# Two transformer blocks on one core: the low weight halves of the query stage move from GpSimd to VectorE, with steps around them reordered

### What is the reference?

```
z = (x * (1 + scale) + shift) @ w_in + b_in            # scale, shift from silu(c) @ w_ada
q, k = rms_norm(z[q]) * q_gain, rms_norm(z[k]) * k_gain; rope(q), rope(k); v = z[v]
attn = softmax(q @ [k_ctx, k].T * 128 ** -0.5) @ [v_ctx, v]     # 8 heads, 2 key and value heads
conv = silu(layer_norm(depthwise_conv31(a * sigmoid(gt)))) @ pw_w + pw_b
m = sigmoid(g0) * attn + sigmoid(g1) * conv + sigmoid(g2) * pool
x = layer_norm(2 ** 0.5 * x + gate * (m @ w_out + b_out)), then a gated feed-forward part
```

### What was edited?

In both layers the low halves of units 4 to 11 of the query stage are made by VectorE, one behind each of the first eight heads and their taps. In layer 1 the modulation steps 24 to 30 go to later units, the copy of the early projection goes behind the fourth unit of the first stage, and the last two high halves of the query stage go behind score tiles 4 and 8. In both layers the table for the exponential is loaded ahead of the value copies, and the taps among the first three tiles are thinned (one before the first tile, none behind tiles 0 and 1, one behind tile 2); layer 1 gets four more ahead of the third gate's units.

```diff
--- before.py
+++ after.py
@@ -55,7 +55,7 @@
 IN2_FIRST = 4
 HALVED = (0,)
 TAPS_AT = ((13, 7, 5, (3, 3, 4, 4, 3, 3, 3, 3, 2, 0), 3, (1, 1, 1, 1), 0),
-           (9, 7, 8, (2, 2, 2, 2, 2, 2, 1, 1, 0, 0), 2, (2, 2, 2, 2), 12))
+           (9, 7, 8, (2, 2, 2, 2, 2, 2, 1, 1, 0, 0), 2, (2, 2, 2, 2), 16))
 CONTEXT_AT = {1: (0, 1), 2: (2, 3), 3: (4,), 4: (5,), 5: (6,), 6: (7,)}
 X_AT = ({j: (2 * j - 6, 2 * j - 5) for j in range(3, 7)}, {2: (0, 1), 3: (2, 3), 4: (4, 5), 5: (6, 7)})
 ORDER_OF_PAIR = (((0, 0), (0, 1), (1, 0), (1, 1), (2, 0), (2, 1)), ((0, 0), (1, 0), (2, 0), (0, 1), (1, 1), (2, 1)))
@@ -106,7 +106,7 @@
 ADA_LATER = ((0, "conv", 4, 2), (0, "gate0", 2, 2), (1, "conv", 4, 1), (1, "gate0", 2, 2))
 ADA_STEPS = CH
 ADA_AT = ({max(u, 3): (u - 2, u - 1) for u in range(2, 3 * CH + 1, 2)},
-          {**{2 * i + 3: (24 + i,) for i in range(CH)}, **{u: (14 + u,) for u in range(18, 24)}, 24: (38, 39)})
+          {**{u: (24 + i,) for i, u in enumerate((5, 7, 9, 11, 13, 15, 16, 17))}, **{u: (14 + u,) for u in range(18, 24)}, 24: (38, 39)})
 ADA_TURNED = ({9: 1, 17: 2, 25: 3}, {18: 4, 25: 5})
 RING, UNIT0, USE = {}, {}, {}
 _n, _u = 0, [0] * SLOTS
@@ -565,10 +565,8 @@
                     nc.gpsimd.tensor_tensor(query_half(WL, m), queries(m), query_half(WH, m).bitcast(f32),
                                             ALU.subtract).then_inc(on(l, "kq_lo"), 1)
 
-            low_halves(RING[0, "qkv"] + 1, RING[0, "u"])
             attention_lows(0)
             low_halves(RING[0, "u"], RING[1, "conv"] + 1)
-            low_halves(RING[1, "qkv"] + 1, RING[1, "u"])
             if 1 in HALVED:
                 attention_lows(1)
             low_halves(RING[1, "u"], RING[1, "up0"] + 1)
@@ -1593,7 +1591,7 @@
                         nc.scalar.activation(like_product(AR[:, B0 + u // 2 * TOK:B0 + u // 2 * TOK + W], W), product(1, W, bank), ACT.Sigmoid,
                                              bias=v1(l, "b_in", B_GATE_IN + u // 2)).then_inc(tile_free[1], 1)
                     refill(l, "conv", i, s)
-                    if l and u == 0:
+                    if l and u == SLOTS - 1:
                         act.wait_ge(ple_mm, 3)
                         for t, a, n in ((3, 0, 1024), (2, 1024, 512)):
                             nc.scalar.activation(PP_EARLY[:, a:a + n], ps(t, 0, n), ACT.Copy).then_inc(tile_free[t], 1)
@@ -1645,6 +1643,7 @@
                 nc.scalar.activation(AR[:, QR:QR + HEADS * (W // P)], ps(2, 512, 512 + HEADS * (W // P)), ACT.Sqrt, bias=Q_EPS).then_inc(tile_free[2], 1)
                 if l == 0:
                     act.wait_ge(*at_least(l, "norm_done", KV_HEADS + HEADS + 2))
+                nc.scalar.preload_act_table_set("natural_log_exp_and_others")
                 for s, n in enumerate((1024, 512)):
                     if s == 0:
                         act.wait_ge(*at_least(l, "v_mm", 1))
@@ -1652,10 +1651,6 @@
                         act.wait_ge(units_used, unit_done(l, "qkv", 2, 3))
                     v = ps(s, 0, n).rearrange("p (k c) -> p k c", c=256) if l else ps(s, 0, n)
                     nc.scalar.activation(value_tiles(l, 4 * s, n // 256), v, ACT.Copy).then_inc(tile_free[s], 1)
-                if l not in HALVED:
-                    for s in (2, 3):
-                        refill(l, "qkv", 2, s)
-
                 def heads(st, q0, nq, nk, also=None):
                     def copy_out(m, o):
                         hh = 2 * m // nq
@@ -1670,9 +1665,12 @@
                         act.wait_ge(*at_least(l, "attn_s", 4 * HEADS))
                         refill(l, "qkv", 2, it - (4 * HEADS - 2))
 
-                nc.scalar.preload_act_table_set("natural_log_exp_and_others")
+                def next_weights(it):
+                    if it in (4, 8):
+                        refill(l, "qkv", 2, 1 + it // 4)
+
                 act.drain()
-                heads("attn", 0, 4, 6, next_query if l in HALVED else None)
+                heads("attn", 0, 4, 6, next_query if l in HALVED else next_weights)
                 if l == 0:
                     heads("attn_ctx", SEQ, 2, 2)
                 if l in HALVED:
@@ -2373,6 +2371,8 @@
 
                 maximum(0)
                 maximum(1)
+                if also:
+                    also(2)
                 for it in range(n):
                     normalized(it)
                     if it + 2 < n:
@@ -2549,11 +2549,13 @@
                 for j in range(KV_HEADS + HEADS):
                     head_norm(j)
                     done = conv_taps(l, done, per_head[j])
+                    if j < 2 * SLOTS:
+                        low_half((RING[l, "qkv"] + 1) * SLOTS + j)
                 done = conv_taps(l, done, behind_heads)
 
                 def more_taps(it):
                     nonlocal done
-                    done = conv_taps(l, done, per_tile[it % 4])
+                    done = conv_taps(l, done, per_tile[it % 4] if it > 2 else int(it == 2))
 
                 dve.wait_ge(tile_free[2], emptied(l, "qkv", 2, KV_HEADS + 1))
                 roots = AR[:, QR:QR + HEADS * (W // P)]
```

### What did one profiled run look like?

One profiled execution on the slowest core, in us unless ns is written; L12 is line 12 of the kernel. 1 busy time (PEld: TensorE's weight loads), 2 busy tenths in 40 slices (PEclk: granted clock), 3 DMA queues, 4 the chain that ended last, 5 costly groups with the idle time before them and its releaser, 6 DMA issues.

```text
span 3144.2 us, 43692 instructions
## 1 busy us (share of the span) xinstructions
PE 3064.6 (97%) x16056; PEld 2598.6 (83%) x16056; DVE 1979.9 (63%) x2784; ACT 1152.7 (37%) x1661; POOL 806.7 (26%) x330
## 2 busy tenths in 40 slices
PE   7999999999999999999999999999999999999998
PEld 5999887899999999997777677778887686777766
DVE  5899987644576164356989985664646466445443
ACT  3122364233243221224334535443223535443443
POOL 0001212233323232231012024511545332233312
PEclk8999999999999999999999999999999999999999
DMA  7442001112212212123541022423233212122212
GB/s 289 175 171 82 28 1 65 45 59 101 81 61 67 73 60 67 61 67 136 193 163 55 1 67 87 144 80 101 94 95 108 75 59 79 54 78 77 78 60 67
DMA packets 77709, 275.25 MB, mean 88 GB/s; under 512 B 8688, under 2 KB 11888, under 8 KB 76656
## 3 DMA queue, kind: packets, MB, share of 16 engines
q1 hardware_dynamic: 70800, 253.94, 24.3%
q10 hardware_dynamic: 6752, 19.14, 1.7%
HBM read 266.75 MB, written 6.29 MB: 87 GB/s over the span
## 4 chain that ended last, share of the span: by engine, by line
PE 89%; DVE 5%; ACT 2%; issue 1%; DVEq 1%; DMA 0%; SPq 0%; ACTq 0%
PE ps L684 53%; PE ps L1065 11%; PE ps L619 5%; PE ps L633 2%; PE ps L800 2%; PE ps L1210 1%; PE ps L872 1%; PE ps L963 1%; PE ps L788 1%; PE ps L993 1%; PE ps L1289 1%; DVE small L2362 1%; PE ps L691 1%; PE ps L1307 1%; PE ps L1016 1%
## 5 line engine op out<-in xcount | busy, mean ns | idle before, releaser
L550 POOL TENSOR_TENSOR w_lo<-w_raw,w_hi 128x1024 fp32r<-128x1024 f32 x308 | 789.8, 2568 | 2195.9 <-ACT w_hi L1398 2195.9
L1398 ACT ACTIVATE w_hi<-w_raw 128x1024 fp32r<-128x1024 f32 x376 | 395.8, 1056 | 561.5 <-PE ps L684 286.6
L684 PE MATMUL ps<-act_hi,w_hi 128*128 128x384 f32 (+1 forms) x2544 | 529.8, 356 | 4.4 <-DVE w_lo L2188 2.5
L684 PE MATMUL ps<-act_hi,w_lo 128*128 128x384 f32 (+1 forms) x2544 | 519.4, 352 | 0.0
L684 PE MATMUL ps<-act_lo,w_hi 128*128 128x384 f32 (+1 forms) x2544 | 519.2, 352 | 0.0
L684 PEld LDWEIGHTS ps<-act_hi,w_hi 128*128 128x128 f32 x2544 | 451.0, 188 | 70.5 <-issue 34.7
L684 PEld LDWEIGHTS ps<-act_hi,w_lo 128*128 128x128 f32 x2544 | 455.0, 188 | 32.4
L684 PEld LDWEIGHTS ps<-act_lo,w_hi 128*128 128x128 f32 x2544 | 454.3, 188 | 32.3 <-issue 0.5
L2256 DVE SCALAR_TENSOR_TENSOR x<-ps,mod,x 128x384 f32<-128x384 f32 (+1 forms) x128 | 64.2, 546 | 277.3 <-PE ps L684 222.7
L2419 DVE SCALAR_TENSOR_TENSOR x<-arena,vec,x 128x512 f32<-128x512 f32 x336 | 228.2, 706 | 0.0
L2411 DVE SCALAR_TENSOR_TENSOR arena<-arena,vec 128x783 f32<-128x783 f32 (+1 forms) x240 | 226.2, 943 | 0.0
(11 more groups left out here) (380 smaller groups left out, 4551.8 us busy)
## 6 DMA issues: line engine op xcount, KB each, us to landing
w_raw<-in_weights SPq DMA_DIRECT2D x376, 512.0 KB, 3.4
arena<-in_ada_w SPq DMA_DIRECT2D x75, 512.0 KB, 4.8
tmp<-in_ada_w SPq DMA_DIRECT2D x21, 512.0 KB, 6.3
x<-in_x SPq DMA_DIRECT2D x2, 1536.0 KB, 19.2
x<-in_x ACTq DMA_DIRECT2D x1, 3072.0 KB, 10.5
arena<-in_pool_w ACTq DMA_DIRECT2D x2, 1024.0 KB, 4.8
x_mid<-x ACTq DMA_DIRECT2D x1, 2048.0 KB, 7.1
x<-x_mid ACTq DMA_DIRECT2D x1, 2048.0 KB, 8.4
```

What stands on the lines that cost most here:

```text
L550: nc.gpsimd.tensor_tensor(WL[:, w], raw, WH[:, w].bitcast(f32), ALU.subtract).then_inc(units_split, 1)
L684: last = nc.tensor.matmul(tile(o, o + b - a), w[:, s * UNIT + k * P:s * UNIT + (k + 1) * P], act[:, k * TOK + a:k * TOK + b], start=(n == ...
L1398: nc.scalar.activation(WH[:, s * UNIT:(s + 1) * UNIT], RAW[:, (s % 2) * UNIT:(s % 2 + 1) * UNIT], ACT.Copy).then_inc(hi_done, 1)
```

### How fast was the old version?

| | |
|---|---|
| median of three runs | 3144.55 us |
| the profiled execution's own time | 3145.95 us |
| its span in the profile | 3144.2 us |
| TensorE busy | 97% |
| VectorE, ScalarE, GpSimd busy | 63%, 37%, 26% |
| chain that ended last: TensorE, VectorE, ScalarE | 89%, 5%, 2% |

### What was expected?

TensorE, busy 97% of the span, was taken as the bound. Terms 2.7 - 1.6 + 3.6 + 8.3 - 1.1 = +11.9 us on the profiled 3145.95 gave 3157.9, less 1.4 for the median: 3156.4, range 3148 to 3163.

### What happened to the run time?

Change in run time: +0.54%.

The changed kernel takes 3162.13 us (median of 5 runs, 3159.27 to 3164.76) against 3144.55 us before (5 runs, 3144.03 to 3147.13): 1.0054 times, 95% interval 1.0043 to 1.0065. It is slower by 17.6 us. The profiled execution took 3161.84 us, with a span of 3159.7 us: 15.9 and 15.5 us more than the one before. The forecast was 3156.4, in a range of 3148 to 3163, with 0.84 on slower.

A forecast was written before the change was run, and what follows sets the result against it.

The forecast's parts named there:

- Bound: Whole kernel: TensorE busy 97% of the span; layer 1's query stage has no gap, so sooner low halves can't gain there.
- Part 1, layer 0: Query stage: VectorE's low half 1 done at 312.6, needed at 309.86; cost 2.7 us, 0 if the root weren't held up.
- Part 1, layer 1: Query stage: late low half 0 delays load, rounding, root and low half 1; cost 8.3 us, lower end 5.5.
- The second wait that was to show it: Layer 1's query stage: TensorE idles 1 to 2 us ahead of the sixth unit, waiting for VectorE's low half.
- Behind that one head costs VectorE: Layer 1's query stage, after the stall: a head costs VectorE 5.4 us, under a unit's 6.0, so the delay doesn't grow.
- Part 2: Layer 1's start: second refilled unit 2.6 us late behind the copy, displaced step 1.0 us more; cost 3.6 us.
- rival (c): New gaps at the second refilled unit, layer 0 and layer 1 lower the clock: up to +5 us, 3161; chance 0.2.
- Part 3, layer 1: First attention tiles: gain 4.8 us, less 0.7 for a channel's end and 3.0 for two GpSimd collisions; -1.1 us.
- Part 3, layer 0: First attention tiles: two taps leave, one comes ahead of the first normalisation; gain between 1.0 and 2.1 us, -1.6 taken.
- The four taps: Layer 1, behind the pooling: 2.6 us of VectorE, covered by 0.1 us or more; cost nothing, 2 us if uncovered.
- (a): Query stages: VectorE, freed from collisions with GpSimd, delivers low half 1 in time; 3138.3 or 3141.3 us; chance 0.07.
- (b): Root not held up or layer 1's bank free in time: total +6.4, near +2 with both; 3147 to 3151; chance 0.12.

The follow-up runs named there:

- e9: Changed kernel with modulation steps and early copy moved back, VectorE's low halves where ready, roundings behind the last tile, taps re-spread: 3145.35 us (before 3144.02).
- e11: e9 with GpSimd making the query stage's low halves again and the changed kernel's per-head taps and 16 later taps: 3145.82 us (before 3144.02).
- e1: Kernel before, with only the low halves of units 4 to 11 moved to VectorE behind a head and its taps: 3159.39 us (before 3144.91).
- e7: Changed kernel with the copy of the early projection back behind the first unit, modulation steps still later: 3157.03 us (before 3145.30).
- e3: Kernel before, with only the early table load, thinned taps, two roundings behind tiles 4 and 8, and four later taps: 3144.43 us (before 3144.91).
- e4: Changed kernel with GpSimd making the low halves of units 4 to 11 again: 3152.63 us (before 3144.91).
- e5: Changed kernel with VectorE's low halves earlier: two behind the keys' rope sums, six behind their head's norm, ahead of its taps: 3154.68 us (before 3145.30).
- e6: Changed kernel with ScalarE's rounding behind head 2 moved from ahead of the second key's root to behind it: 3158.90 us (before 3145.30).
- e10: e9 with the changed kernel's later modulation steps and the copy of the early projection behind the first unit: 3148.12 us (before 3144.02).

### Why was the prediction right, and where not?

- **Bound.** Right: nothing that makes a low half sooner could gain. e9 against e11 shows it from the other side.
- **Part 1, layer 0** (2.7 us): measured 2.6, waits of 1.84 for the root and 0.64 for low half 1; the unit that was to start at 312.6 started at 312.53.
- **Part 1, layer 1** (8.3 us): measured 9.7. Up to the sixth unit the working holds: the stage had begun 7.1 us late, and less that the root began at 1647.8 (1654.90 - 7.08; worked out 1648.1), the second reciprocal at 1648.7 (1648.9), and the unit at 1657.6 (1657.7). The second wait that was to show it, 1 to 2 us ahead of this unit, isn't there: the fifth unit ran at granted clock 0.50 and filled that time (2.3 us more than at full clock), and VectorE's low half 1 was done at 1664.50, 0.2 us ahead of the sixth unit's start. So this slow clock cost next to nothing by itself. What was missed is the sentence "Behind that one head costs VectorE ... under the 6.0 us of a unit, so it doesn't grow". It looked at VectorE alone. ScalarE's next rounding (1669.72) waited 12.69 us for the load that low half 1 had held up, the square of the fifth head stands behind it, and TensorE's sums waited 0.98 and its next product 0.34 us for that: 1.3 us. And this load took 4.9 us to land where the sum has 3.5; with 3.5, by my estimate from these rows, the square would have been done by 1670.0, ahead of the product's end at 1670.4, and neither would have waited. It took as long in e1 (5.0 us), while the loads of this stage took 3.4 to 4.3 us before; why stays open.
- **Part 2** (3.6 us): measured 4.9, and 4.9 to 7.3 in the six kernels that have it. The mechanism, the place and both terms were right. The copy's wait was 2.79 to 3.80 us, and the unit behind it started 1496.02 - 1490.72 = 5.3 us later than before, of which 2.1 had been there ahead of the stage: 3.2 us (2.6 worked out). The displaced step cost its 1.1 us (1.0 worked out), ahead of unit 16 and not here: it had filled a wait before, and without it the wait only grew by as much (e7: 3.45 instead of 2.45 us, the unit started equally late). What the sum lacked is the clock, which I had put into rival (c) though the gap was certain: the step ran at 1.94 us instead of 1.06, the unit behind it at 2.67 instead of 2.12, 1.4 us together. That SP's later unit loads cost nothing held: no other unit of the stage waited.
- **Part 3, layer 1** (-1.1 us): measured -1.2, with its terms near: the first exponential 2.45 to 1.17 us (1.3 worked out), the three waits behind it, 0.29, 1.46 and 2.29 us, gone (3.5 worked out), the two collisions 1.51 and 1.48 us (1.5 each); the channel's end cost 1.40, where I took 0.7 for its sum alone and forgot that the next channel's copy stands there too.
- **Part 3, layer 0** (-1.6 us): measured -0.5, and +0.8 alone. The step that failed is reading a wait's removal as time: what is late next was not asked. It was GpSimd's low half of the queries, by 1.15 us.
- **The four taps** (0): the stretch to the mean measured +1.0, and 0.6 of it is theirs, as in e3 and e4 (0.6 each): a wait of 0.44 us within the mean and some 0.2 in the groups around. The cover of 0.1 us that I named was no cover. The other 0.34 us is at the pooling (0.98 for 0.64), ahead of these taps; e5 and e7 have it, e1, e3 and e4 don't, so it takes parts 1 and 3 together, and its cause is not shown.
- Nearly all errors went one way, to slower, and add up to 4.6 us; the stage sum is 16.5 us, of which the profiled execution shows 15.5, as the one before spent 1.0 us more at its very end. The median of 3162.13 lies 5.7 us above the forecast and 0.9 us inside the range, whose upper end was meant for rival (c). Of the 4.6 us only 1.4 are (c)'s clock, so that the range held is partly luck.
- **Rivals.** (a) was true of the work and not of the time: e1 shows the stage longer by 10 us with VectorE relieved. (b) is what e6 shows, and it did not happen. (c) did happen at the second refilled unit and in layer 1's query stage (granted clock 0.66 and 0.50), not in layer 0. In the first it cost the 1.4 us above, in the second next to nothing.

The Trainium skill ("SBUF — State Buffer", "Who interferes with whom") has an operation of VectorE with two SBUF inputs and one of GpSimd exclude each other; the ropes' 26.5 us against 13.7, the gating's 692 ns against 1232 and the tap of 2.05 us agree.

### What carries over to other kernels?

Before giving an engine the work of another, follow the buffer and not the busy time: what can't be loaded until this is done, which in-order queue holds the instruction that waits for the load, and what stands behind it there. The same eight low halves cost nothing where they stand ready (e9) and 12 us where each comes one head late. When a gap is taken out of a tight loop, write down who is late next, and count a gain only once it has passed the next stage that the same engine bounds: at the pooling e9 lost over half of what it had gained in the attention, and e11 all of it.

### What was not expected of the hardware?

The clock behind a gap is not a function of the gap. At the first refilled unit of layer 1 TensorE does the same eight products in every kernel, behind a wait for the same low half; at full clock they take 2.12 us. Behind a wait of 2.45 us they took 2.86 (before, e9), 2.88 (e1) and 3.56 us (e11), behind 2.8 us between 2.64 (e5) and 3.64 us (e6), and behind 3.45 us 2.12 in e7 and 3.48 in e10. Windows over that group, e7, then e10 (the granted clock is the third value from the end):
```profile
1483.20:1485.40 2.20, 2.17 (x9) 1.80 (x10) 2.06 (x5) 0.00 (x0) 0.00 (x0) 1.00 0.38 86
```
```profile
1483.70:1487.20 3.50, 3.46 (x9) 2.77 (x10) 3.35 (x6) 0.00 (x0) 0.00 (x0) 0.56 0.63 205
```
The first has the full 2.4 GHz, the second is mostly at 1.2. The spread is mostly in where the slow clock begins, for the next eight products make up for it. From the start of the first group to the start of the unit's third one it is 3.8 us in e7 and 5.1 to 5.4 us in the thirteen others. The third group of e7, then of e10:
```profile
1487.01 1.97 PE L682 MATMUL ps<-act_lo,w_hi 128*128 128x512 f32 x8
```
```profile
1489.10 1.97 PE L682 MATMUL ps<-act_lo,w_hi 128*128 128x512 f32 x8
```
So a gap of 2.45 to 3.45 us here cost itself and either 1.3 to 1.6 us more or nothing. The Trainium skill ("TensorE: Matmul & The Clock Gate", "What's actually happening") has an idle array at half rate; e10 agrees (0.56), while e7 shows no fall after the same idle time (1.00). What decides between them stays open.
